# A transformer and mixer stack in fp32: unread TensorE products in three attention tails, output normalised by tile, two clears moved to ScalarE

## The diff under test

Unread products are laid into the last units and behind the last value product of the three attentions. The transposed output is made tile by tile: the reciprocal and the product of the first query tile wait for its own last unit only. In the dilated attention the maximum is negated by the reduction itself. The clears of GHF and GLF move from GpSimd to ScalarE, behind the norm. At each RMS norm one weight split (with what hangs on it) moves from ahead of the norm's statistics to behind them. In the forgetting attention the low part of the output is made before the next steps of the state scan.

```diff
-            def turn_out(stage, src, made):
-                for f in range(0, 4, 2):
-                    u = use((stage, "tf", f), free=(s_gl.sem, GLB[stage] + f // 2 + 1))
-                    e.wait_ge(*made)
-                    for ff in range(2):
-                        for m in range(2):
-                            t = e.transpose(...)
-                    t.then_inc(u.fill[0], 1)
+            def turn_out(stage, src, tiles):
+                us = [use((stage, "tf", f), free=(s_gl.sem, GLB[stage] + f // 2 + 1)) for f in range(0, 4, 2)]
+                for m in range(2):
+                    e.wait_ge(s_ot.sem, tiles + m + 1)
+                    for f in range(4):
+                        u = us[f // 2]
+                        t = e.transpose(...)
+                        if m and f % 2:
+                            t.then_inc(u.fill[0], 1)
...
             for i in range(18):            # dilated attention
                 if i < 16:
                     att_scores(i)
+                if i >= 15:
+                    busy(3 if i == 16 else 2)
                 if i >= 2:
                     att_value(i - 2)
...
-            turn_out("att", T1, (s_ot.sem, 2))
+            busy(3)
+            turn_out("att", aot, 0)
+            busy(2)
             for s in range(4):
                 down(s, GLB["att"] + s // 2 + 1, s == 0, s == 3)
...
-            turn_out("fox", fot, (s_ot.sem, 4))
+            busy(3)
+            turn_out("fox", fot, 2)
+            busy(4)
...
             for i in range(18):            # mLSTM
                 if i < 16:
                     mls_scores(i)
+                if i >= 15:
+                    busy(2)
                 if i >= 2:
                     mls_value(i - 2)
                 if i < 12:
                     mls_project(i // 4 + 1, i % 4)
+                elif i < 17:
+                    busy(2)
...
+            busy(4)
...
             post(3, ("ffn", 1))            # ScalarE
+            for x in (GHF, GLF):
+                A(act(v3(x[:, :], 16), ident.unsqueeze(1).to_broadcast([P, 16, P]), ACTF.Copy, scale=0.0))
...
-            e.wait_ge(s_clear.sem, 2)
+            A.wait()
...
+            hi_to(FIRST["fox"] + 19)
             high_out("fox")
...
             def stage_done(stage, j):      # VectorE
-                lo_to(ends[STAGE[stage]] - 1 + LOOK)
+                lo_to(ends[STAGE[stage]] - 2 + LOOK)
...
             def pre(n):
                 diagonals(rms(st_pre, 8 * n + 4))
+                if n:
+                    lo_to(ends[n - 1] - 1 + LOOK)
                 split_features(n)
...
                 if n == 3:
+                    lo_to(ends[n] - 1 + LOOK)
                     split_features(4)
...
-            def normalize_out(o_, made):
-                e.wait_ge(*made)
-                V(e.reciprocal(rd, den))
-                V.wait()
+            def normalize_out(o_, units):
                 for qt in range(2):
+                    e.wait_ge(s_exp.sem, units - 1 + qt)
+                    V(e.reciprocal(rd[:, 8 * qt:8 * qt + 8], den[:, 8 * qt:8 * qt + 8]))
+                    e.wait_ge(s_val.sem, units - 1 + qt)
+                    V.wait()
                     V(tt(...), s_ot)
...
-                V(red(mx[:, c:c + 1], sbf, ALU.max))
-                V.wait()
-                V(ts(mx[:, c:c + 1], mx[:, c:c + 1], -1.0, None, ALU.mult), s_neg)
+                V(e.tensor_reduce(mx[:, c:c + 1], sbf, AX.X, ALU.max, negate=True), s_neg)
...
-            e.wait_ge(s_val.sem, 16)
-            normalize_out(T1, (s_exp.sem, 16))
+            normalize_out(aot, 16)
...
-            e.wait_ge(s_val.sem, 32)
-            normalize_out(fot, (s_exp.sem, 32))
+            normalize_out(fot, 32)
+            lo_to(FIRST["fox"] + 19)
+            low_out("fox")
             next(states, None)
-            low_out("fox")
-            for n in range(FIRST["fox"] + 19, FIRST["fox"] + 23):
+            next(states, None)
+            for n in range(FIRST["fox"] + 20, FIRST["fox"] + 23):
...
-            e.wait_ge(s_y.sem, 16)         # GpSimd
-            for x in (GHF, GLF):
-                G(e.memset(x[:, :], 0.0), s_clear)
```

More of the change, by code:

```diff
@@ L439, in build @@
         aSb = [T1[:, 0:768], T1[:, 768:1536], T2[:, 0:768]]
+        aot = T1[:, 768:1792]
         r = Region(AR, 0, ARENA)
@@ L445, in build @@
         fcf, fcw = r.take(256)[0:8, :], r.take(256)[0:8, :]
-        fot = AR[:, r.at:r.at + 1024]
+        fot = AR[:, r.at + 256:r.at + 1280]
         fSb, fpts = [r.take(256) for _ in range(3)], [r.take(256) for _ in range(2)]
@@ L510, in build @@
         s_trig, s_ang, s_grot, s_ys = (sig(f"s_{n}_made") for n in ("trig", "ang", "grot", "ys"))
-        s_clear, s_rows = sig("s_heads_cleared"), sig("s_headrows_made")
+        s_rows = sig("s_headrows_made")
         s_lsa, s_lsd, s_cpos = sig("s_logsig_act"), sig("s_logsig_dve"), sig("s_cpos_made")
@@ L668, in turn @@
                 t.then_inc(u.fill[0], 1)
-            def turn_out(stage, src, made):
-                for f in range(0, 4, 2):
-                    u = use((stage, "tf", f), free=(s_gl.sem, GLB[stage] + f // 2 + 1))
-                    e.wait_ge(*made)
-                    for ff in range(2):
-                        for m in range(2):
-                            t = e.transpose(bank(u.b, ff * 256 + m * P, ff * 256 + m * P + P),
-                                            src[:, m * 512 + (f + ff) * P:m * 512 + (f + ff + 1) * P], ident)
-                    t.then_inc(u.fill[0], 1)
+            def turn_out(stage, src, tiles):
[4 more added lines that the diff above has]
+                        u = us[f // 2]
+                        t = e.transpose(bank(u.b, f % 2 * 256 + m * P, f % 2 * 256 + m * P + P),
+                                        src[:, m * 512 + f * P:m * 512 + (f + 1) * P], ident)
+                        if m and f % 2:
+                            t.then_inc(u.fill[0], 1)
             e.wait_ge(s_in.sem, 32)
```

## What the kernel has to compute

```python
# dilated attention, 3 groups x 8 heads; the groups share one softmax denominator
s = einsum('bqhe,bkhe->bhqk', q, k) + bias ; s = where(mask, s, -inf)
m = max(s) ; p = exp(s - m) ; l = sum(p) ; o = einsum('bhqk,bkhe->bqhe', p, v) / l
x = x + gate * rms_norm(o @ att_w_out, g_post)

# forgetting attention beside the s5 scan
s = qh @ kh * scale + cb[..., :, None] - c[..., None, :] ; p = softmax(where(mask, s, -inf))
att = p @ vh
y = gelu(s5_scan(u)) ; y = y * sigmoid(y @ w_glu + b_glu)
h = layer_norm(alpha * h + concat([att, y]) @ w_out)

# mLSTM, then its projection
h = num / max(abs(den), exp(-m_t)) ; h = h * sigmoid(o) ; h = h @ w_out
```

## The kernel as it stood

| what | value |
|---|---|
| time, median of 3 | 1653.53 us (1648.7 to 1653.79) |
| the profiled execution | 1654.72 us, span 1652.9 us |
| mean granted TensorE clock | 0.964 |
| PE busy / VectorE / ScalarE / GpSimd | 92% / 72% / 49% / 7% |
| chain that ended last | PE 66%, DVE 18%, DMA 6%, ACT 4%, issue 4% |
| dilated attention, TensorE idle in the last units | 1.83, 0.89 and 1.76 us; clock 0.50 from about 584 to 601 us |
| forgetting attention's tail | clock 0.50 from 940 to 944 us, 0.79 from 944 to 948 |
| mLSTM's tail | clock 0.50 from 1368 to 1384 us, full from 1388 |
| norm ahead of the forgetting attention | GpSimd memsets of 1.81 and 1.80 us at 819.96 and 821.71; the first small TENSOR_SCALAR of the same norm elsewhere: 0.17 us |

### Profiler output for the unedited kernel

How to read it: one execution, slowest core, us unless ns; L and a number is a source line. 1 busy time by engine, 2 the same in 40 slices (tenths; PEclk the granted TensorE clock), 3 DMA queues, 4 the chain that set the end, 5 groups by cost and what they waited for, 6 DMA issues and landing times.

```text
span 1652.9 us, 26122 instructions
## 1 busy us (share of the span) xinstructions
PE 1521.4 (92%) x10336; PEld 1383.5 (84%) x10336; DVE 1182.9 (72%) x1711; ACT 801.8 (49%) x1159; POOL 108.9 (7%) x65
## 2 busy tenths in 40 slices
PE   2978999999999989999899799999989999899996
PEld 2878698899999869999788578999968987899995
DVE  5867676777656546688678956888977763788885
ACT  2331343334443335545565326667726453577773
POOL 0000000000000000199200000000020000000000
PEclk9989999999999979999989898999999997999999
DMA  9675379998555415555533107999914540599991
GB/s 358 227 225 179 124 243 320 317 315 298 152 154 180 126 52 180 175 168 176 171 90 115 39 26 295 342 328 324 316 39 132 157 146 14 184 375 322 317 322 61
DMA packets 183135, 333.98 MB, mean 202 GB/s; under 512 B 12237, under 2 KB 126437, under 8 KB 183013
## 3 DMA queue, kind: packets, MB, share of 16 engines
q1 hardware_dynamic: 183012, 332.31, 59.7%
HBM read 331.18 MB, written 1.09 MB: 201 GB/s over the span
## 4 chain that ended last, share of the span: by engine, by line
PE 66%; DVE 18%; DMA 6%; ACT 4%; issue 4%; SPq 1%; DVEq 0%; ACTq 0%
PE PSA L535 14%; PE PSA L538 12%; PE PSA L540 12%; PE PSA L539 12%; DMA AD<-ada_w 6%; DVE WL L1607 5%; PE PSB L538 5%; PE PSB L540 5%; PE PSB L539 5%; DVE ACC L1604 2%; PE PSB L535 2%; DVE AR L1607 1%; ACT WH L1194 1%; DVE AR L1604 1%; DVE T L1607 1%
## 5 line engine op out<-in xcount | busy, mean ns | idle before, releaser
L1607 DVE TENSOR_TENSOR WL<-WR,WH 128x1024 fp32r<-128x1024 f32 x352 | 448.5, 1302 | 122.9 <-ACT WH L1194 122.4
L1194 ACT CAST WH<-WR 128x1024 fp32r<-128x1024 f32 x352 | 354.2, 1049 | 106.2 <-PE PSB L540 37.9
L538 PE MATMUL PSA<-XH,WH 128*128 128x256 f32 x1312 | 378.7, 289 | 14.9 <-DVE WL L1607 13.1
L540 PE MATMUL PSA<-XH,WL 128*128 128x256 f32 x1312 | 374.0, 285 | 0.0
L539 PE MATMUL PSA<-XL,WH 128*128 128x256 f32 x1312 | 372.7, 284 | 0.0
L538 PEld LDWEIGHTS PSA<-XH,WH 128*128 128x128 f32 x1312 | 250.9, 191 | 20.6 <-DVE WL L1607 14.2
L538 PE MATMUL PSA<-WH,XH 128*128 128x256 f32 x864 | 247.3, 286 | 7.2 <-DVE WL L1607 2.7
L539 PEld LDWEIGHTS PSA<-XL,WH 128*128 128x128 f32 x1312 | 251.5, 192 | 1.3 <-issue 0.5
L540 PEld LDWEIGHTS PSA<-XH,WL 128*128 128x128 f32 x1312 | 249.9, 190 | 0.0
L540 PE MATMUL PSA<-WH,XL 128*128 128x256 f32 x864 | 242.6, 281 | 0.0
L539 PE MATMUL PSA<-WL,XH 128*128 128x256 f32 x864 | 242.5, 281 | 0.0
(11 more groups left out here) (237 smaller groups left out, 1905.5 us busy)
## 6 DMA issues: line engine op xcount, KB each, us to landing
WR<-ffn_w_in SPq DMA_DIRECT2D x88, 512.0 KB, 5.2
AD<-ada_w SPq DMA_DIRECT2D x84, 512.0 KB, 5.1
AR<-moe_w_down SPq DMA_DIRECT2D x56, 512.0 KB, 6.8
AR<-moe_w_gate SPq DMA_DIRECT2D x48, 512.0 KB, 5.9
AR<-moe_w_up SPq DMA_DIRECT2D x48, 512.0 KB, 6.3
WR<-ffn_w_out SPq DMA_DIRECT2D x44, 512.0 KB, 4.5
WR<-att_w_qkv SPq DMA_DIRECT2D x36, 512.0 KB, 5.0
WR<-moe_w_gate SPq DMA_DIRECT2D x32, 512.0 KB, 5.7
```

What stands on the lines that cost most here:

```text
L538: e.matmul(o, lh, rh, start=start, stop=False, skip_group_check=True)
L540: return e.matmul(o, ll, rh, start=False, stop=stop, skip_group_check=True)
L1194: A(e.copy(hi_slot(m), raw_slot(m)), s_hi)
L1607: return e.tensor_tensor(o, i, j, op)
```

## Measured

Change in run time: -1.0%.

The changed kernel takes 1635.79 us (1634.39 to 1638.6, four runs) against 1651.12 us before (four runs); the ratio is 0.9898, 95% interval 0.9873 to 0.9924, so about 16.8 us less. The profiled execution took 1634.39 us.

A forecast was written before the change was run, and what follows sets the result against it. TensorE sets the end almost everywhere, but in attention tails it waits for the softmax chain and its clock falls to half. Savings 5.5 + 3 + 1.5 + 2.5 - 1.5 = 11 us give 1642.5 us, range 1635 to 1652.

The forecast's parts named there:

- the price of the new order: Attention ends: shorter maximum step some 0.5 us in the first, output split before the state work 1.5 in the second.
- At full clock the value groups, the transposes and the projection save some 5 us in the first tail: First attention's tail: value groups 0.7 and 0.7 us, transposes 1.3, transposed output about 0.6, projection's first half-clock part about 2.5.
- the wait of 1.83 us: Attention tail: TensorE wait after which the clock fell; three unread products of about 0.45 us each cover most of it.
- The shorter maximum step takes some 0.5 us off: First attention's tail: the shorter maximum step saves some 0.5 us more, within about 5.5 us together.
- the 0.6 us for the transposed output: First attention's tail: the transposed output saves about 0.6 us at full clock.
- The memset costs 1.85 us, and the following transposes may keep their clock, about 3 us: Second attention: clearing on ScalarE removes 1.85 us from a tiny VectorE operation; transposes may keep their clock; about 3 us.
- Splitting the output before the state work brings 1.5 us: Second attention's tail: projection starts some 2 us sooner, but the states end no earlier, so 1.5 us counted.
- The unread products bring about 2.5 us net in the third tail: Third tail, at 0.50 clock from 1365: unread products bring the clock back earlier, at their own price; about 2.5 us net.
- The moved split costs 1.5 us over the norms: Norms: the split behind the norm delays the feature splits by about 0.6 us in the first stage; 1.5 us loss counted.

The follow-up runs named there:

- the trace with the early fall: Changed kernel with the weight split put back ahead of each norm's statistics; clock fell at 575.1, 4.3 us ahead of the first fill; 1640.86 us, ratio 0.9916.

## Looking back

### Why the prediction had the direction and missed the shares

The forecast was 11 us less (1642.5 us, range 1635 to 1652); measured were 16.8, with the median at the low edge of the range. **The main cause is the new order of the attentions' ends**, the output by tile, the shorter maximum step and the low part of the output ahead of the state scan: alone, on the kernel before, it brought 9.8 us (6.5 to 13.2) of the 17. The clears on ScalarE brought 4.1 us alone (1.2 to 7.1). The unread products, called fills below, brought 2 to 5 us (by the ratios and by the medians), which is not clear of noise, and the moved weight split nothing that shows. **The step of the prediction that failed is the price of the new order**: it stood in the sum with 0.5 us in the first attention and 1.5 in the second, while some 7.5 of the 11 us were put on the clock that the unread products would keep up or bring back. That the measured time still lies inside the range is in part luck: the order was priced too low and the clock too high.

- **At full clock the value groups, the transposes and the projection save some 5 us in the first tail**: the mechanism is real, the share was wrong. The forecast took the wait of 1.83 us for the place where the clock falls, and let three products fill it. In the three traces with the products there in which the clock had not fallen earlier, it stayed at 1.00, and the stretch over this tail took 59.6 us, against 61.7 or 61.8 in three traces with the same order and no products. In the other two traces with the products the clock had fallen before the first of them, and they saved under 1 us there: 66.2 against 66.6 with the new order, 66.9 against 67.8 without it. Where in the tail the clock falls differs between traces of one and the same kernel (10.2 us at half clock in one, 23.9 in the other, and 4.9 us of time between them), and the kernel before had been read in one trace alone, with 17.1 us. With every added product taken out the kernel took 1640.71 us against 1635.85 with them, for all three tails together. The terms named for this tail also add up to 6.3 us (0.7, 0.7, 1.3, 0.6, 2.5 and 0.5), not to the 5.5 that entered the sum.
- **The shorter maximum step takes some 0.5 us off**: this is the term that failed. The order was read as a small addition to the clock; the output by tile has no price of its own, unless the 0.6 us for the transposed output, which stands among the savings of the clock, is meant. Two chains are shorter with no clock in them. From the start of a reduction to the start of its exponential it is 0.19 us less in each of 16 units (1.17 to 0.99 us, and 0.78 to 0.59 in the units of half the size), in every trace with the new order. The step from the last value product to the first projection product shrank from 4.41 to 3.04 us, both at half clock. The units of the first attention took 128.7 us in the mean of the three kernels without the new order and 126.9 in the mean of the eight with it; the clock fell for 3.4 us among these units in two of the three, and in none of the eight, and the third took 127.5. Without fills, the stretch over the end of that attention was 66.8 us in the mean of two kernels without the order (65.8 and 67.8) and 63.0 in the mean of four traces with it, part of which is less time at half clock. The end of the forgetting attention went from 110.2 to 107.9. So 1.8 + 3.8 + 2.3 = 7.9 us lie where the order works, its share of the clock included. They come from few traces and are not a division of the 9.8 us: in the trace of the order alone, 13.7 us shorter than that of the kernel before, another 6.1 lie at the norm ahead of the forgetting attention, where the small VectorE operation happened not to stall, and it is open whether the order has a part in that. In the kernel with the order and the moved split that operation did stall, and the stretch was still 4.3 us shorter, as the clock stayed up.
- **The memset costs 1.85 us, and the following transposes may keep their clock, about 3 us**: right in kind. The stretch over this norm fell from 50.9 to between 44.7 and 45.0 us in all six traces with ScalarE clears, and with the clears alone the kernel was 4.1 us faster. Where the small operation stalled, TensorE waited 3.4 us instead of 1.5, and the stretch took 46.5, 48.4 or 50.9 us, by how long the clock then stayed at half.
- **Splitting the output before the state work brings 1.5 us**: the first projection product did start earlier (by 1.1 to 2.4 us from a common point, in the traces with the new order), and 3.3 us are saved by the end of that stage in the trace of the changed kernel (110.6 to 107.3), over half of it in the mean of the traces without fills (107.9).
- **The unread products bring about 2.5 us net in the third tail**: 0.7 us, 78.6 to 77.9. They cut the time at half clock there from 20.5 to 3.4 us, and their own work took most of it back: twenty of them at 0.45 us are about 9 us of work, an estimate, and TensorE's idle time in this stretch only fell from 6.7 to 4.2 us. That the clock is worth having there shows in one trace without them, in which it fell later and for 6.8 us only: 74.9 us.
- **The moved split costs 1.5 us over the norms**: no loss shows, though one of a few us would be hidden by the noise. With the split put back ahead of the norms the changed kernel took 0.9916 of the time before against 0.9898 and 0.9895 with it, inside each other's intervals, and the order alone took 0.9941 with the split ahead and 0.9933 with it moved.

TensorE's clock, in this case: the time at half clock after 560 us fell from 93 us to 41 or 42. In the kernel without its fills it was 72 and 83 us, so the fills took 30 us or more of it away, and only 2 to 5 us of time came of that: a fill is TensorE work itself, 39 of them here (the prediction counted about 30), and its instructions took twice as long at half clock. The Trainium skill, "TensorE: Matmul & The Clock Gate", section "What's actually happening", says of a kernel's start that the number of products at the lower clock varies from run to run of one kernel. In a tail the two traces of the kernel without fills agree, with falls at 584.4 and 576.7 us, and so a forecast from a single trace had a scatter of 5 us in one tail built in.

What stays open: the stretch ahead of the dilated attention was shorter in the traces of the kernels with the new order (427.3 us in the mean of eight, against 429.3 of three), though nothing but the weight split differs there, and two of those eight do not have it moved; those two took 428.1 and 426.0 us and the other six 424.3 to 428.5, so this looks like chance, which was not tried further. Which of the three parts of the order brings how much was not tried apart.

### What to carry to other kernels

Shorten the chain that TensorE waits for first: the 0.19 us of each maximum step showed in every trace with the new order, and in most of them the clock was at half for less of the tail behind it. Unread products are worth placing where a real wait follows and the clock has not fallen yet, which in the trace with the early fall would have meant some units sooner (not tried); with no wait left under them they are ordinary work at full or double price. Before a tail is priced by its granted clock, read it in a second trace of the same kernel, and keep GpSimd clears away from the small VectorE steps of a norm.

### What the runs showed of the hardware

- Beside two memsets of 128x2048 on GpSimd, 1.8 us each and back to back, an in-place VectorE operation on 128x2 elements took 2.01 to 2.02 us in four traces, until the second memset ended; in a fifth it took 0.27 us and got in between. The operation ahead of it, on the same 128x2 elements, took 0.15 us beside the same memsets. The Trainium skill, "SBUF — State Buffer", section "Who interferes with whom", says that VectorE's two-port modes and GpSimd exclude each other for a whole instruction, and that the order of issue decides who waits. The stalls fit the first part, with 2.02 us against 0.17 beside ScalarE's clears; which mode the operation ran in, the traces do not show. The order of issue does not settle it here: by the records the operation starts some 0.2 us before the second memset in all five traces, and in four of them it ended only with that memset.
- ScalarE clears the same tensors in 1.90 us each, in a wait of the kernel (its next work came 1.8 us after the second clear), and the same VectorE operation takes 0.17 us beside it.
- Four fill instructions (two unread products) took 1.03 to 1.13 us at full clock and 2.07 at half; six took 1.46 to 1.51 us and 2.77.
- In one trace the clock stayed at half from 576.7 to 600.6 us, although the records show TensorE 21.3 us busy of these 23.9.
